# Feed-forward entry and exit by token block: order of down products, norm steps and transposes

## What was changed

At the exit, the last two steps' down products are taken out of the step order: block 0 gets those of both steps first, then block 1, and the first transposes of the next norm stand inside block 1's last products. VectorE takes block 0's norm ahead of block 1's adds. The filler products at this seam are gone, and the third value pass comes ahead of block 1's transposes. At the entry, VectorE makes the first low part ahead of the last add, the second block's transposes move half a pass later, and three filler products become one.

```diff
@@ -591,10 +591,15 @@
                     norm_transposed(0, (2, 3))
                     until(H)
                 else:
-                    norm_squares(2, range(4))
-                    norm_transposed(2, (0, 1))
+                    norm_squares(2, (0, 1))
+                    until(base + H - 3)
+                    norm_transposed(2, (0,))
+                    norm_squares(2, (2,))
+                    norm_transposed(2, (1,))
+                    norm_squares(2, (3,))
+                    until(base + H - 2)
+                    norm_transposed(2, (2, 3))
                     until(base + H)
-                    norm_transposed(2, (2, 3))
 
                 def value(t, l=l):
                     src = full(l, f"v{t}")
@@ -672,9 +677,8 @@
                 norm_squares(2 * l + 1, (0, 1))
                 until(base + MIX_PIECES + H - 3)
                 norm_squares(2 * l + 1, (2,))
-                norm_transposed(2 * l + 1, (0,))
+                norm_transposed(2 * l + 1, (0, 1))
                 norm_squares(2 * l + 1, (3,))
-                norm_transposed(2 * l + 1, (1,))
                 until(base + MIX_PIECES + H - 2)
                 norm_transposed(2 * l + 1, (2, 3))
                 until(base + MIX_PIECES + H)
@@ -697,24 +701,40 @@
                     act.wait_ge(first_turned, 1)
                     nc.scalar.copy(by_block(fh_hi[:, 0, :, :]),
                                    bank[3][:, :].rearrange("p (k t a) -> p k t a", k=2, t=TB)).then_inc(fh_h, 1)
-                    with act.Fori(0, (STEPS - 1) // 2) as r:
-                        for s in range(2):
-                            first = q0 + 4 + 6 * s
-
-                            def loop_split(lo, hi, first=first):
-                                for n in range(lo, hi):
-                                    q = first + H + n
-                                    split(q, turn=16 * r + 16 * (q // 2 // R + 1), used=12 * r + q - H + 1)
-                            loop_split(0, 2)
-                            act.wait_ge(piece_used, 12 * r + first + 2)
-                            nc.scalar.activation(sg[:, :], bank[0][:, :], ACT.Silu).then_inc(sg_done, 1)
-                            loop_split(2, 4)
-                            act.wait_ge(hf_done, 2 * r + s + 2)
-                            nc.scalar.copy(fh_hi[:, 1 - s, :, :],
-                                           hf[:, 1 - s, :].rearrange("p (k t) -> p k t", k=2)).then_inc(fh_h, 1)
-                            loop_split(4, 6)
-                    cur[0] = q0 + 4 + 6 * (STEPS - 1) + H
-                    until(q0 + FFN_PIECES + H - 2)
+                    def ffn_step(r, s):
+
+                        first = q0 + 4 + 6 * s
+
+                        def loop_split(lo, hi):
+                            for n in range(lo, hi):
+                                q = first + H + n
+                                split(q, turn=16 * r + 16 * (q // 2 // R + 1), used=12 * r + q - H + 1)
+                        loop_split(0, 2)
+                        act.wait_ge(piece_used, 12 * r + first + 2)
+                        nc.scalar.activation(sg[:, :], bank[0][:, :], ACT.Silu).then_inc(sg_done, 1)
+                        loop_split(2, 4)
+                        act.wait_ge(hf_done, 2 * r + s + 2)
+                        nc.scalar.copy(fh_hi[:, 1 - s, :, :],
+                                       hf[:, 1 - s, :].rearrange("p (k t) -> p k t", k=2)).then_inc(fh_h, 1)
+                        loop_split(4, 6)
+
+                    with act.Fori(0, (STEPS - 1) // 2 - 1) as r:
+                        ffn_step(r, 0)
+                        ffn_step(r, 1)
+
+                    cur[0] = q0 + FFN_PIECES - 8
+                    until(q0 + FFN_PIECES - 6)
+                    act.wait_ge(piece_used, q0 + FFN_PIECES - 12)
+                    nc.scalar.activation(sg[:, :], bank[0][:, :], ACT.Silu).then_inc(sg_done, 1)
+                    until(q0 + FFN_PIECES - 4)
+                    act.wait_ge(hf_done, STEPS - 1)
+                    nc.scalar.copy(fh_hi[:, 1, :, :], hf[:, 1, :].rearrange("p (k t) -> p k t", k=2)).then_inc(fh_h, 1)
+                    until(q0 + FFN_PIECES)
+                    act.wait_ge(piece_used, q0 + FFN_PIECES - 6)
+                    nc.scalar.activation(sg[:, :], bank[0][:, :], ACT.Silu).then_inc(sg_done, 1)
+                    act.wait_ge(hf_done, STEPS)
+                    nc.scalar.copy(fh_hi[:, 0, :, :], hf[:, 0, :].rearrange("p (k t) -> p k t", k=2)).then_inc(fh_h, 1)
+                    until(q0 + FFN_PIECES + H - 4)
 
 
             act.wait_ge(dif_done, 1)
@@ -867,7 +887,7 @@
                 else:
                     def add_ffn(p):
                         if p < 3:
-                            dve.wait_ge(y_full, 1 + (1, 1, 2)[p])
+                            dve.wait_ge(y_full, 2 + p)
                         else:
                             dve.wait_ge(piece_used, FFN_BASE + FFN_PIECES)
                         residual_add(p, bank[4 + p], 2)
@@ -875,20 +895,22 @@
                     add_ffn(0)
                     add_ffn(1)
                     first_square(2, 0)
+                    mean_square(2, 0)
+                    scaled(2, 0)
+                    scaled(2, 1)
                     add_ffn(2)
-                    mean_square(2, 0)
+                    turned_low(2, 0)
                     add_ffn(3)
-                    scaled(2, 0)
                     first_square(2, 1)
+                    until(base + H - 3)
                     mean_square(2, 1)
-                    scaled(2, 1)
-                    turned_low(2, 0)
+                    turned_low(2, 1)
                     scaled(2, 2)
-                    turned_low(2, 1)
                     scaled(2, 3)
-                    until(base + H)
+                    until(base + H - 2)
                     turned_low(2, 2)
                     turned_low(2, 3)
+                    until(base + H)
                 dve.wait_ge(al_full, l + 1)
                 nc.vector.tensor_copy(al[0:2 * RANK, :].rearrange("p (b a) -> p b a", b=2),
                                       unturned(bank[UNIT_BANK["alow"]][0:2 * RANK, 0:SEQ])[:, 0, :, :]).then_inc(al_done, 1)
@@ -1052,7 +1074,7 @@
                 def add_mixer(p, l=l):
                     t, half = p // 2, p % 2
                     if t == 0:
-                        dve.wait_ge(y_full, 3 * l + 1)
+                        dve.wait_ge(y_full, 4 * l + 1)
                     else:
 
                         dve.wait_ge(piece_used, MIX_BASE[l] + MIX_PIECES - 2 + 2 * half)
@@ -1100,11 +1122,11 @@
                 scaled(n, 0)
                 scaled(n, 1)
                 until(base + MIX_PIECES + H - 3)
+                turned_low(n, 0)
                 add_mixer(3)
-                turned_low(n, 0)
                 first_square(n, 1)
+                turned_low(n, 1)
                 mean_square(n, 1)
-                turned_low(n, 1)
                 scaled(n, 2)
                 scaled(n, 3)
                 until(base + MIX_PIECES + H - 2)
@@ -1145,7 +1167,7 @@
                                             by_block(fh_hi[:, 0, :, :].bitcast(F32)), ALU.subtract).then_inc(fh_l, 1)
                     dve.sem_inc(sg_done, 1)
                     dve.sem_inc(hf_done, 1)
-                    with dve.Fori(0, (STEPS - 1) // 2) as r:
+                    with dve.Fori(0, (STEPS - 1) // 2 - 1) as r:
                         for s in range(2):
                             q = q0 + 4 + 6 * s + H
                             for n in range(4):
@@ -1153,8 +1175,13 @@
                             hidden(2 * r + s + 2, 1 - s, 12 * r + q0 + 8 + 6 * s)
                             for n in range(4, 6):
                                 split(q + n, done=12 * r + q + n + 1)
-                    cur[0] = q0 + 4 + 6 * (STEPS - 1) + H
-                    until(q0 + FFN_PIECES + H - 2)
+
+                    cur[0] = q0 + FFN_PIECES - 8
+                    until(q0 + FFN_PIECES - 4)
+                    hidden(STEPS - 1, 1, q0 + FFN_PIECES - 10)
+                    until(q0 + FFN_PIECES)
+                    hidden(STEPS, 0, q0 + FFN_PIECES - 4)
+                    until(q0 + FFN_PIECES + H - 4)
 
 
             def r2(at):
@@ -1628,16 +1655,19 @@
             pe.wait_ge(base_in, 16)
             for l in range(DEPTH):
                 base = MIX_BASE[l]
-                if l:
-                    keep_warm(6, bank[3])
-                transposes(2 * l, 0, 0)
+                if l == 0:
+                    transposes(0, 0, 0)
                 transposes(2 * l, 0, 1)
-                keep_warm(3, bank[3])
+                if l == 0:
+                    keep_warm(3, bank[3])
                 value_pass(base, 0, 0, 8 * l)
                 value_pass(base, 1, 0, 8 * l)
+                if l:
+                    value_pass(base, 2, 0, 8 * l)
                 transposes(2 * l, 1, 0)
                 transposes(2 * l, 1, 1)
```

(48 more changed lines are left out.)

## The computation

```python
def rmsnorm(x, g):
    xf = x.astype(jnp.float32)
    y = xf * lax.rsqrt(jnp.mean(xf * xf, axis=-1, keepdims=True) + EPS)
    return (y * g.astype(jnp.float32)).astype(x.dtype)

def swiglu(h, w_gate, w_up, w_down):        # (1024 x 2816), (1024 x 2816), (2816 x 1024)
    return (jax.nn.silu(h @ w_gate) * (h @ w_up)) @ w_down

def reference(x, ...):
    for l in range(DEPTH):                  # DEPTH = 2
        x = x + token_mixer(rmsnorm(x, ln1_g[l]), w_in[l], ...)
        h = rmsnorm(x, ln2_g[l])
        j = l // 2
        if l % 2 == 0:
            x = x + swiglu(h, ffn_w_gate[j], ffn_w_up[j], ffn_w_down[j])
        else:
            x = x + moe(h, w_router[j], moe_w_gate[j], moe_w_up[j], moe_w_down[j])
    return rmsnorm(x, final_g)
```

## The kernel as it stood

| | |
|---|---|
| time, median of 3 runs | 1423.16 us (1421.0 to 1423.52) |
| time of the profiled execution | 1421.68 us |
| its span in the profile | 1419.9 us |
| TensorE busy | 1403.7 us, 99% |
| VectorE busy | 440.5 us, 31% |
| ScalarE busy | 303.0 us, 21% |
| mean granted clock of TensorE | 0.995 of full speed |
| idle time of TensorE ahead of its 11680 expert matmuls | 0.3 us |
| TensorE in the chain that ended last | 96% of the span |
| DMA, 560 to 900 us (experts) | 417 GB/s, TensorE busy 340 of 340 us |

### One profiled run, no edit

One profiled execution on the slowest core, in us unless ns is written; L12 is line 12 of the kernel. 1 busy time (PEld: TensorE's weight loads), 2 busy tenths in 40 slices (PEclk: granted clock), 3 DMA queues, 4 the chain that ended last, 5 costly groups with the idle time before them and its releaser, 6 DMA issues.

```text
span 1419.9 us, 34785 instructions
## 1 busy us (share of the span) xinstructions
PE 1403.7 (99%) x16053; PEld 878.4 (62%) x16053; DVE 440.5 (31%) x720; ACT 303.0 (21%) x427; POOL 136.3 (10%) x165
## 2 busy tenths in 40 slices
PE   9999999999999999999999999999999999999996
PEld 7999999999899993354354354354344344344343
DVE  6775765555776563110110110110110110110122
ACT  6554454444636440000000000000000000000001
POOL 2650000000363000000000000000000000000000
PEclk9999999999999999999999999999999999999998
DMA  9755556566465457999999999999999999999994
GB/s 326 253 179 179 178 179 207 193 208 205 132 206 206 171 186 298 416 420 419 417 419 419 414 419 411 415 419 409 414 420 411 413 420 411 412 421 410 419 418 168
DMA packets 132140, 462.76 MB, mean 326 GB/s; under 512 B 8531, under 2 KB 66673, under 8 KB 117666
## 3 DMA queue, kind: packets, MB, share of 16 engines
q1 hardware_dynamic: 126418, 449.94, 81.4%
q0 software_dynamic: 2448, 7.93, 1.4%
q10 hardware_dynamic: 3136, 2.75, 0.6%
HBM read 455.74 MB, written 4.86 MB: 324 GB/s over the span
## 4 chain that ended last, share of the span: by engine, by line
PE 96%; DVE 2%; issue 1%; ACT 0%; POOL 0%; DMA 0%; POOLq 0%; DVEq 0%; SPq 0%
PE bank L1527 94%; PE bank L1678 1%; DVE w_lo L781 1%; PE bank L1562 0%; DVE mem L817 0%; DMA x<-in_x_dram 0%; DVE mem L1041 0%; ACT mem L564 0%; DVE mem L1004 0%; PE bank L1774 0%; PE bank L1649 0%; POOL ors L1480 0%; PE bank L1711 0%; POOL rs L1420 0%; DVE x L1310 0%
## 5 line engine op out<-in xcount | busy, mean ns | idle before, releaser
L1527 PE MATMUL bank<-mem 128*32 128x448 f32 (+2 forms) x11680 | 878.7, 462 | 0.3
L1527 PEld LDWEIGHTS bank<-mem 128*32 128x32 f32 (+1 forms) x11680 | 382.3, 110 | 496.0 <-issue 377.6
L781 DVE TENSOR_TENSOR w_lo<-mem,w_hi 128x1024 fp32r<-128x1024 f32 x178 | 223.9, 1277 | 116.7 <-ACT w_hi L540 115.6
L1366 DVE TENSOR_TENSOR mem<-mem,bank 128x448 f32<-128x448 f32 x48 | 26.9, 617 | 722.3 <-PE bank L1527 722.3
L1527 PE MATMUL bank<-xt_hi,w_hi 128*128 128x256 f32 x832 | 230.1, 277 | 0.2 <-DVE w_lo L781 0.2
L1527 PE MATMUL bank<-xt_lo,w_hi 128*128 128x256 f32 x832 | 228.8, 275 | 0.0
L1527 PE MATMUL bank<-xt_hi,w_lo 128*128 128x256 f32 x832 | 228.8, 275 | 0.0
L540 ACT CAST w_hi<-mem 128x1024 fp32r<-128x1024 f32 x178 | 184.5, 1049 | 161.8 <-PE bank L1527 160.4
L1527 PEld LDWEIGHTS bank<-xt_hi,w_hi 128*128 128x128 f32 x832 | 159.6, 192 | 1.4 <-issue 0.8
L1527 PEld LDWEIGHTS bank<-xt_lo,w_hi 128*128 128x128 f32 x832 | 159.7, 192 | 0.3
L1527 PEld LDWEIGHTS bank<-xt_hi,w_lo 128*128 128x128 f32 x832 | 159.7, 192 | 0.0
(11 more groups left out here) (210 smaller groups left out, 726.5 us busy)
## 6 DMA issues: line engine op xcount, KB each, us to landing
mem<-in_eg_dram SPq DMA_DIRECT2D x128, 896.0 KB
mem<-in_eu_dram SPq DMA_DIRECT2D x128, 896.0 KB
mem<-in_ed_dram SPq DMA_DIRECT2D x112, 1024.0 KB
mem<-in_w_in_dram SPq DMA_DIRECT2D x39, 1024.0 KB, 5.9
mem<-in_fg_dram SPq DMA_DIRECT2D x11, 1024.0 KB, 5.3
mem<-in_fu_dram SPq DMA_DIRECT2D x11, 1024.0 KB, 5.3
mem<-in_fd_dram SPq DMA_DIRECT2D x11, 1024.0 KB, 4.9
mem<-in_w_br_dram SPq DMA_DIRECT2D x8, 1024.0 KB, 5.4
```

What stands on the lines that cost most here:

```text
L781: nc.vector.tensor_tensor(w_lo[:, q % H, :], src, w_hi[:, q % H, :].bitcast(F32), ALU.subtract).then_inc(lo_done, 1)
L1366: nc.vector.tensor_tensor(h, h, by_pair(bank[3 + g]), ALU.mult).then_inc(ehf_done, 1)
L1527: return nc.tensor.matmul(out, lhs, rhs, start=first, stop=last, skip_group_check=True)
```

## Expected

The prediction took TensorE to set the time, with the norm's chain causing fillers and waits at the exit. Gains of 1.9 us (exit) and 0.8 (entry), 2.7 off 1423.16, gave about 1420.4 us, range 1418.7 to 1422.0.

## Timing with the edit

The edit hardly moved the run time (-0.24%).

With the change the kernel takes 1418.33 us (median of 18 runs, 1417.59 to 1421.12), and the kernel before beside it 1422.05 us (median of 18 runs). One of those 18 took 1629.99 us, a slow run, and the ratio leaves it out. The ratio is 0.9976, with a 95% interval of 0.997 to 0.9983: faster by 0.24%, which is 3.4 us. The profiled execution took 1418.39 us, its span is 1416.6 us (1419.9 before).

The account below looks back on a forecast made before the run.

Parts of the forecast that it names:

- within 0.2%: Whole kernel: the outcome of a time within 0.2% of before, chance 0.53, against faster 0.43 and slower 0.04.
- The mechanism: Both seams: TensorE sets the time, so what a seam gives back should reach the end; exit 1.9 to 2.0 us, entry 0.8.
- The entry: Feed-forward's entry: low part ahead of the add and one filler start the first gate product near 179.4 us, 0.8 us gained.
- the exit's new waits: Feed-forward's exit: VectorE's weight splits and the chain leave waits of 0.1, 0.3 and 0.5 us, net gain 1.9 to 2.0.
- the start of the count: Whole kernel: the time before the change, taken as 1423.16 us, from which the gain was subtracted.
- the sum: Both seams: 1.9 us at the exit plus 0.8 at the entry, 2.7 us in all.
- The way it could have ended slower: Exit: last hidden tile and postponed weight splits keep TensorE waiting and lower its clock, near 1424 us; chance of slower 0.04.

## Review

### Why the mechanism of the prediction held and its number missed

The prediction held that each seam was bound by the norm's chain and hidden by fillers, that the change hides the chain behind products, and that 2.7 us would go, from 1423.16 to 1420.4 us with a range from 1418.7. The time is 1418.33 us, 0.4 us below the range, and 3.4 us were gained by the ratio (0.9976, 0.997 to 0.9983). It gave "within 0.2%" the larger chance; the gain is 0.24%.

**The mechanism: right, and the main cause.** The gain is TensorE's wait for the norm, now covered by down products. The exit, from the first down product of the last two steps to layer 1's low-rank products, fell from 20.20 to 17.83 us, and the entry, from the first transposes of the feed-forward's norm to the filler behind the first pass, from 15.04 to 14.14 us. That is 2.37 + 0.90 = 3.27 us, where the profiled span fell by 3.3; the differences elsewhere, up to half a microsecond, cancel in these two executions. Two runs take the exit's cause apart. With only the last step's down products ordered by token block, and the wait filled with zeros so that the clock stays up, the exit took 19.97 us: the 12 further products behind block 0's sums are worth 2.14 us. With the deep order kept but block 1's add ahead of block 0's norm, it took 20.31 us. Both are needed, the deep cover and block 0's norm ahead of block 1's adds: at the full clock, either without the other leaves the exit within 0.3 us of its old length.

**Not the fillers.** The change has eleven filler products fewer, 2.4 us of TensorE by their distance of 0.216 us, close to the gain. But the kernel before with the same eleven taken out was not faster (ratio 1.0009, 0.9999 to 1.0018): TensorE waited 1.8 us at the exit instead, its granted clock fell to half behind it, and the exit took 21.40 us.

**The entry: right.** Three fillers and a wait for the low part behind the last add were to shrink by 0.8 us; the first gate product moved from 3.33 to 2.44 us behind the first transposes, and with the entry part alone the stretch was shorter by 0.88 us.

**The step that failed, the exit's new waits: 0.9 us foreseen, 0.5 measured.** The prediction put 0.1 us of wait ahead of the first transposes, 0.3 ahead of the third value pass and 0.5 ahead of the fourth (a value pass is six of layer 1's first products; the third is the first to need the second half's low part). The first two are not there. It counted the 3.9 us of 18 products from block 0's complete sums and set against them the 3.93 us that the kernel before takes from its first add to the first scaled half. Two things make that too long. Each half of the sums now has its own signal, so the first add need not wait for the other half: it starts when VectorE is done with two weight splits, 0.3 us before the sums are complete. And the chain from first add to first scaled half is 3.7 us, as block 1's adds no longer stand in it. So the first scaled half is there 3.4 us behind the sums, 0.5 us before TensorE wants it, and the low part for the third value pass is done 0.3 us ahead of that pass. Only the fourth pass waits, for a weight split: it starts 1.19 us behind its eight transposes where 0.79 is the rate without a wait, and the low-rank products wait 0.13 more, behind block 1's low parts. So the exit gave 2.37 us and not 1.9 to 2.0.

**The larger part of the miss, the start of the count: 1.1 us too high.** The prediction subtracted from the median of three runs, 1423.16 us, though they lay 2.5 us apart. Over 18 runs the kernel before has 1422.05. Of the 2.1 us between the forecast and the measured time, 1.1 is this, 0.6 the sum (3.3 against 2.7), and 0.4 is left between the sum read from the traces and the difference of the medians (3.7), which the runs' scatter covers: one kernel's runs lie 2.6 to 5.0 us apart, highest to lowest, leaving out one of 1629.99 us. From 1422.05 us the same sum and the same range would have been 1419.3 us, from 1417.6 to 1420.9, and the measured time would lie within. It would also lie within with the start as it was and 3.3 us in the sum (1418.1 to 1421.4), so it took both errors to leave the range.

**The way it could have ended slower: half seen.** The prediction feared the last hidden tile, covered by 12 products instead of 24. Its low part was done at 348.37 us, and the first product that needs it came at 348.63, without a wait: on VectorE it stands ahead of the postponed weight splits. The granted clock stayed at 1.00 at the exit. But the clock price was real where a wait was made on purpose: with only the last step's down products by token block and no fillers the exit took 21.66 us, 1.69 us more than with nine fillers in the wait.

### What to carry to other kernels

Where TensorE works through blocks and a chain of small steps stands between their sums and the next products, count the products that lie between the first block's sums and the first use, and make them as long as the chain: here 18 products of 0.216 us against 3.4 us of chain. Reorder the engine that carries the chain as well, since one add that waits for the other block's sums costs all of it. Fillers come away last, when the wait behind them is gone: a busy share of 99% held 2.9 us of zeros and waits at one seam, and taking the zeros alone made that seam longer by 1.2 us.

### What the hardware showed that was not expected

- A short wait does not always lower the clock. 1.8 us of idle time in two pieces was followed by the half clock in the kernel before without its fillers, and so were 1.93 us in the change with only the last step's down products by token block; 2.26 us in the change with block 1's add first were not, each in the one execution that was profiled. What decides was not looked for. The Trainium skill, "TensorE: Matmul & The Clock Gate", section "What's actually happening", says that the gate follows how busy TensorE has been recently and that its timing is not tied to the kernel's start; these three waits do not speak against that, and no run here tests it.
- The clock fell in layer 1's routing in seven of the eight profiled executions, whatever was done at the seams. Its cost there shows in the time from the first add of layer 1's last norm to the gather of the experts: 13.45 us with the clock at 1.00 throughout (the kernel before without its fillers), 13.57 with the change, 13.92 before, and 15.23 with the entry part alone, where it was at half for all of 530 to 535 us, so up to 1.8 us. A seam's 0.9 us can be read from the stretch in a timeline, and not from the time of one execution.
- In the profiled execution of the exit part alone the clock was also low between 10 and 20 us (0.83), which moved everything behind by 1.9 us; the stretches at the seams were the same to 0.01 us.
